# RWKV decode state update split over DVE and Pool, S5 readout on Pool, in a hybrid decoder trunk

**Profile.** How to read it: one execution, slowest core, us unless ns; L and a number is a source line. 1 busy time by engine, 2 the same in 40 slices (tenths; PEclk the granted TensorE clock), 3 DMA queues, 4 the chain that set the end, 5 groups by cost and what they waited for, 6 DMA issues and landing times.

```text
span 9642.0 us, 82623 instructions; the slowest of 8 cores (9584.3 to 9642.0 us)
## 1 busy us (share of the span) xinstructions
PE 4016.2 (42%) x17836; PEld 1996.9 (21%) x17836; DVE 4665.0 (48%) x11752; ACT 2250.5 (23%) x5677; POOL 271.9 (3%) x334
## 2 busy tenths in 40 slices
PE   1446344724463456245635553555356300031003
PEld 0123122312231223122312221222123200020001
DVE  6553655255526552655265426544553304921193
ACT  1332133113321332133213321331232200011000
POOL 0000000000000000000000000000000000000000
PEclk8657655765576558655865576567657655555555
DMA  2004200510051006100600160024003452064305
GB/s 49 12 11 66 38 14 9 80 40 14 10 86 21 10 10 96 29 9 10 101 11 10 17 109 9 10 31 77 9 10 55 72 21 18 10 102 24 22 0 88
DMA packets 431870, 341.84 MB, mean 35 GB/s; under 512 B 149536, under 2 KB 417568, under 8 KB 430624
## 3 DMA queue, kind: packets, MB, share of 16 engines
q0 software_dynamic: 268960, 272.65, 20.0%
q1 hardware_dynamic: 162432, 63.90, 4.4%
HBM read 591.45 MB, written 17.70 MB: 63 GB/s over the span
## 4 chain that ended last, share of the span: by engine, by line
PE 32%; DVE 30%; issue 15%; DMA 12%; ACT 10%; DVEq 1%; ACTq 0%; SPq 0%; POOL 0%; POOLq 0%
PE p_PF L321 26%; DVE scratch L321 23%; DMA scratch<-st_shift 6%; PE p_PHb L321 6%; ACT scratch L321 5%; ACT L321 2%; DMA scratch<-d 2%; ACT s_xnT L321 2%; DVE s_xnT L321 1%; DMA scratch<-s5w 1%; DVE s_tmpt L321 1%; DVE s_small L321 1%; DMA s_wring<-w_up 1%; DVEq L269 1%; DVE s_xn L321 1%
## 5 line engine op out<-in xcount | busy, mean ns | idle before, releaser
L321 PE MATMUL p_PF<-scratch 128*128 128x128 bf16 (+4 forms) x4512 | 1096.3, 332 | 1581.3 <-DVE scratch L321 1312.2
L321 DVE TENSOR_TENSOR scratch<-scratch 128x256 f32<-128x256 f32 (+4 forms) x1490 | 1143.1, 787 | 641.1 <-ACT scratch L321 458.4
L321 PE MATMUL p_PF<-s_xnT,s_wring 128*128 128x512 bf16 (+1 forms) x5120 | 1129.9, 390 | 370.6 <-DVE s_mixed L321 146.1
L321 ACT ACT_TABLE_LOAD x440 | 564.5, 1283 | 2445.3 <-DVE scratch L321 1857.4
L321 PEld LDWEIGHTS p_PF<-scratch 128*128 128x128 bf16 (+1 forms) x4512 | 538.4, 134 | 2049.2 <-issue 1957.1
L321 PE MATMUL p_PHb<-scratch 128*128 128x128 bf16 (+3 forms) x2528 | 691.9, 313 | 335.7 <-DVE scratch L321 228.8
L321 PEld LDWEIGHTS p_PF<-s_xnT,s_wring 128*128 128x128 bf16 x5120 | 515.8, 111 | 954.1 <-issue 587.2
L321 DVE TENSOR_TENSOR scratch<-p_PF,scratch 128x128 bf16<-128x128 f32 (+2 forms) x1014 | 297.7, 294 | 460.7 <-PE p_PF L321 310.7
L321 ACT CAST scratch<-p_PF 128x128 bf16<-128x128 f32 x1728 | 426.6, 268 | 360.4 <-PE p_PF L321 270.9
L321 ACT COPY scratch<-p_PF 128x128 bf16<-128x128 bf16 (+3 forms) x499 | 165.4, 332 | 1412.7 <-PE p_PF L321 509.0
L321 DVE TENSOR_TENSOR scratch<-scratch,p_PF 128x512 bf16<-128x512 f32 (+2 forms) x225 | 135.2, 601 | 633.0 <-PE p_PF L321 620.0
(11 more groups left out here) (150 smaller groups left out, 5719.0 us busy)
## 6 DMA issues: line engine op xcount, KB each, us to landing
s_wring<-w_up POOLq DMA_DIRECT2D x110, 1024.0 KB, 10.0
s_wring<-w_in POOLq DMA_DIRECT2D x50, 1024.0 KB, 15.5
s_wring<-w_down POOLq DMA_DIRECT2D x100, 512.0 KB, 6.6
scratch<-s5w SPq DMA_DIRECT2D x40, 512.0 KB
s_wring<-w_out POOLq DMA_DIRECT2D x20, 1024.0 KB, 8.4
s_wring<-w_gate POOLq DMA_DIRECT2D x20, 1024.0 KB, 13.5
s_h<-xp SPq DMA_DIRECT2D x4, 2048.0 KB
y_p<-s_h SPq DMA_DIRECT2D x4, 2048.0 KB
```

The costliest lines, as they stand in the source:

```text
L321: inst = getattr(self.eng[e], meth)(*args, **kw2)
```

**Starting point.**

| | before |
|---|---|
| time, median of 2 runs | 9688.6 us |
| profiled execution, its own time | 9643.02 us |
| its span, slowest core (core 6) | 9642.0 us |
| spans of the 8 cores | 9584.3 to 9642.0 us |
| DVE busy | 4665.0 us (48%) |
| PE busy | 4016.2 us (42%) |
| ACT busy | 2250.5 us (23%) |
| POOL busy | 271.9 us (3%) |
| chain that ended last | PE 32%, DVE 30%, issue 15%, DMA 12%, ACT 10%, POOL 0% |

**Computes.**

```python
# A: RWKV-7, matrix state s of 64x64 (i, j) per head and sequence
def step(s, inp):
    r_t, w_t, k_t, v_t, kk_t, a_t = inp
    s_kk = jnp.einsum('bhij,bhj->bhi', s, kk_t)
    s = (s * w_t[:, :, None, :]
         - s_kk[..., None] * (kk_t * a_t)[:, :, None, :]
         + v_t[..., None] * k_t[:, :, None, :])
    return s, jnp.einsum('bhij,bhj->bhi', s, r_t)
# C: S5, 16 groups of a 64-dim complex diagonal state
_, _, h_re, h_im = lax.associative_scan(_complex_linear_op, (a_re, a_im, bu_re, bu_im), axis=1)
y = (jnp.einsum('btgp,gcp->btgc', h_re, lp['s5_c_re'])
     - jnp.einsum('btgp,gcp->btgc', h_im, lp['s5_c_im']))
```

**Patch.** The six readout operations of each S5 tile are issued on Pool, in prompt and decode blocks. In the decode update, rows 0 to 41 of i stay on DVE and rows 42 to 63 have their seven elementwise operations per step on Pool; all reductions stay on DVE. Each part has tile objects of its own (state, temporary, `skk`, `Ys`). The state load is issued in two pieces behind the gather of `RW` instead of at the start of the mixer, and the state and `Ys` are stored in two pieces each.

```diff
-            k.tt(v3(gr), v3(t1), tcb, MUL)
-            k.tt(v3(gi), v3(t2), tsb, MUL)
-            k.tt(bur[:, 0:nt_], gr[:, 0:nt_], gi[:, 0:nt_], SUB)
-            k.tt(v3(gr), v3(t2), tcb, MUL)
-            k.tt(v3(gi), v3(t1), tsb, MUL)
-            k.tt(bui[:, 0:nt_], gr[:, 0:nt_], gi[:, 0:nt_], ADD)
+            RB = dbg.get("rb_eng", "pool")
+            k.tt(v3(gr), v3(t1), tcb, MUL, eng=RB)
+            k.tt(v3(gi), v3(t2), tsb, MUL, eng=RB)
+            k.tt(bur[:, 0:nt_], gr[:, 0:nt_], gi[:, 0:nt_], SUB, eng=RB)
+            k.tt(v3(gr), v3(t2), tcb, MUL, eng=RB)
+            k.tt(v3(gi), v3(t1), tsb, MUL, eng=RB)
+            k.tt(bui[:, 0:nt_], gr[:, 0:nt_], gi[:, 0:nt_], ADD, eng=RB)
...
-            k.dma("sp", S, I["st_wkv"][l])
...
-        S3 = S.re("p (i j) -> p i j", j=64)
-        T3 = tmp3.re("p (i j) -> p i j", j=64)
         k.tt(KKA, RW[:, :, 4, :], RW[:, :, 5, :], MUL)
-        bi = lambda v: v.un(1).bc([128, 64, 64])
-        bj = lambda v: v.un(2).bc([128, 64, 64])
+        ISPL = dbg.get("ispl", 42)
+        parts = []
+        for (i0, i1, eng) in ((0, ISPL, "dve"), (ISPL, 64, "pool")):
+            if i1 <= i0:
+                continue
+            ni = i1 - i0
+            S_ = T(S.ap[:, i0 * 64:i1 * 64].rearrange("p (i j) -> p i j", j=64), f"S_{eng}", scr=True)
+            T_ = T(tmp3.ap[:, i0 * 64:i1 * 64].rearrange("p (i j) -> p i j", j=64), f"T3_{eng}", scr=True)
+            k_ = T(skk.ap[:, i0:i1], f"skk_{eng}", scr=True)
+            Y_ = T(Ys.ap[:, :, i0:i1], f"Ys_{eng}", scr=True)
+            k.dma("sp", S_.re("p i j -> p (i j)"), I["st_wkv"][l][:, i0 * 64:i1 * 64])
+            parts.append((i0, i1, ni, eng, S_, T_, k_, Y_))
         for t in range(DEC_T):
-            k.tt(T3, S3, bi(RW[:, t, 4, :]), MUL)
-            k.op("dve", "tensor_reduce", out=skk, in_=T3, axis=AX.X, op=ADD)
-            k.tt(S3, S3, bi(RW[:, t, 1, :]), MUL)
-            k.tt(T3, bj(skk), bi(KKA[:, t, :]), MUL)
-            k.tt(S3, S3, T3, SUB)
-            k.tt(T3, bj(RW[:, t, 3, :]), bi(RW[:, t, 2, :]), MUL)
-            k.tt(S3, S3, T3, ADD)
-            k.tt(T3, S3, bi(RW[:, t, 0, :]), MUL)
-            k.op("dve", "tensor_reduce", out=Ys[:, t, :], in_=T3, axis=AX.X, op=ADD)
-        k.dma("sp", O["o_wkv_s"][l], S, is_output=True)
-        k.dma("sp", D2[l], Ys.re("p t i -> p (t i)"))
+            for (i0, i1, ni, eng, S_, T_, k_, Y_) in parts:
+                bi = lambda v: v.un(1).bc([128, ni, 64])
+                bj = lambda v: v.un(2).bc([128, ni, 64])
+                k.tt(T_, S_, bi(RW[:, t, 4, :]), MUL, eng=eng)
+                k.op("dve", "tensor_reduce", out=k_, in_=T_, axis=AX.X, op=ADD)
+                k.tt(S_, S_, bi(RW[:, t, 1, :]), MUL, eng=eng)
+                k.tt(T_, bj(k_), bi(KKA[:, t, :]), MUL, eng=eng)
+                k.tt(S_, S_, T_, SUB, eng=eng)
+                k.tt(T_, bj(RW[:, t, 3, i0:i1]), bi(RW[:, t, 2, :]), MUL, eng=eng)
+                k.tt(S_, S_, T_, ADD, eng=eng)
+                k.tt(T_, S_, bi(RW[:, t, 0, :]), MUL, eng=eng)
+                k.op("dve", "tensor_reduce", out=Y_[:, t, :], in_=T_, axis=AX.X, op=ADD)
+        for (i0, i1, ni, eng, S_, T_, k_, Y_) in parts:
+            k.dma("sp", O["o_wkv_s"][l][:, i0 * 64:i1 * 64], S_.re("p i j -> p (i j)"), is_output=True)
...
+        for (i0, i1, ni, eng, S_, T_, k_, Y_) in parts:
+            k.dma("sp", D2[l].re("p (t i) -> p t i", t=8)[:, :, i0:i1], Y_)
```

More of the change, by code:

```diff
@@ L1192, in mixer_a @@
+        for (i0, i1, ni, eng, S_, T_, k_, Y_) in parts:
+            k.dma("sp", O["o_wkv_s"][l][:, i0 * 64:i1 * 64], S_.re("p i j -> p (i j)"), is_output=True)
+        Ysd = [p_[7] for p_ in parts]
+        for (i0, i1, ni, eng, S_, T_, k_, Y_) in parts:
+            k.dma("sp", D2[l].re("p (t i) -> p t i", t=8)[:, :, i0:i1], Y_)
         for b in range(SB_PER):
```

**Effect.** The edit cost 3.7% of the run time.

| | before | after |
|---|---|---|
| time, median | 9656.24 us (10 runs) | 10001.86 us (11 runs) |
| lowest, highest | 9614.48, 9755.26 | 9968.25, 10125.15 |
| ratio | 1 | 1.037, 95% interval 1.0319 to 1.0421 |
| profiled execution, span | 9642.0 us | 9986.5 us (core 2) |
| DVE busy | 4665.0 us | 4472.2 us |

The kernel became slower by 346 us. The ratio compares only executions in which no half of the chip ran slow, so it is not exactly that of the two medians. DVE lost 193 us of busy time and Pool gained 932 us. The first fence is the profile page after, busy times and chain; the second is its Pool groups (busy us, mean ns | idle before).

The account below looks back on a forecast made before the run. The prediction took DVE as the limit where the change acts. It summed 9688.6+230+27+72+50+35 (base, prompt readout, decode pairs, decode steps, engine holds, load and stores) to about 10100 us, range 9900 to 10330.

Parts of the forecast that it names:

- The readout only changes engine: S5 readout of a tile pair: moved to Pool, nothing runs beside it, since both tiles reach it together and buffers are reused.
- Pool takes twice DVE's time: Elementwise operations on Pool: estimated at twice DVE, between a floor of DVE's own 0.60 us and a ceiling of 3.3 us.
- 7.2 us more per pair: S5 readout in prompt blocks: twelve operations on Pool cost 7.2 us more per pair, +230 us over 32 pairs.
- The eight decode pairs: S5 readout in decode: eight pairs at 0.28 us an operation, +27 us.
- the sum of 44.3 us a step: Decode update: 26.1+3.0+15.2=44.3 us a step against 39.8, with DVE standing behind Pool's dependent operations; +72 us.
- half of a possible further 6 for engines holding each other up: Decode steps: two Pool operations overlapping DVE might hold it up while they read, another 97 us; half counted, +50.
- The state load, priced at 13 us a layer: Decode: formerly hidden 2 MB load now follows the gather, 13 us a layer at about 160 GB/s; with split stores +35.
- The other side, Pool at DVE's rate, about 9650 us: Rival: readout costs nothing, decode step falls to 36.7 us, about 9650 us, no change; chance of within 2% 0.09.

**Why the prediction was right.**

The prediction was 10100 us, in a range of 9900 to 10330; the kernel took 10001.86 us, 346 us over the 9656.24 of before. The forecast rise was 411 us, on the 9688.6 us that the two executions known then gave. So of the 98 us between forecast and result 32 lie in that base and 66 in the terms.

**The main cause.** The S5 readout went from DVE to a Pool that takes twice as long, with little for DVE to do beside it: in the traced pair the twelve operations of 128x512 took 14.91 us in place of 7.3, and DVE then stood waiting for 14.75 us in place of 5.43. With this part of the change alone the kernel took 1.027 times the time of before (1.0215 to 1.0324), three quarters of the loss. The decode split alone took 1.0121 times (1.0077 to 1.0165). Their product, 1.039, is the loss measured (1.037, 1.0319 to 1.0421).

**"The readout only changes engine": right in the main.** It was argued that both tiles of a pair reach the readout together and that the next pair needs their buffers, so that nothing of DVE's could fill the time. DVE stood idle from 180.1 to 194.8 us in the traced pair. The two tiles do not quite reach it together: Pool began at 172.5, while DVE still had its last scans and small operations to do until 180.1.

**"Pool takes twice DVE's time": right.** No row showed it; it was an estimate. Pool took 1.24 us for 512 elements against DVE's 0.60, and 3.02 for 1408 against the 1.52 that DVE's rows give for as many, 2.1 and 2.0 times. The Trainium skill (GPSIMD Engine Reference, section 3.1) states 1.96 for an fp32 add of 2048 elements; the trace agrees.

**"7.2 us more per pair": close, two terms missing.** The fronts of the pairs moved apart by 6.6 us on average in the first stage, over 32 pairs 210 us where 230 were forecast. In the pair taken apart, the readout cost 7.6, 2.3 came back since Pool begins while DVE still has scans and small operations to do, and 2.0 were lost on the matmuls behind, which ran about half the time at 1.2 GHz where they had been at 2.4 (mean granted clock 0.77 in place of 0.98). That the two missing terms nearly cancel was not foreseen. The eight decode pairs, forecast at +27, took 1.9 us more each (14.5 in place of 12.7), +15: the 0.28 us counted per operation is its whole duration, while on DVE two in a row take 0.48 and the next starts 0.40 after the first.

**Decode: the sum of 44.3 us a step, and half of a possible further 6 for engines holding each other up.** Measured 48.4 against 40.4, 16 times 8.05 is +129 us, where 72 + 50 were forecast. DVE's in-order wait for Pool's five dependent operations was as priced (five operations in 15.10 against 15.2). The hold is real: DVE's own part with the first small reduction ended 31.5 us into the step, against the 27.6 that its operations need alone. That is 3.9 us a step, a little over the half counted. The full 6 did not come because the first of Pool's two early operations ran beside DVE's first reduction, which kept its 2.95 us. The half was counted as a hedge, without seeing this, so its fit is luck.

**The state load, priced at 13 us a layer: wrong.** It was priced as 2 MB at 160 GB/s, all of it behind the gather (the load of `RW`, which DVE awaits anyway). Both steps failed. With only this load moved behind the gather, all 2 MB were there within 8.8 us of the issue (some 240 GB/s, an estimate from the two), and 4.3 of these passed before the gather had released DVE. DVE waited 7.8 us for the load in both layers together, where 26 were forecast, and the kernel took 0.9997 times the time of before (0.9963 to 1.0031, too wide to tell by itself). The 160 GB/s were means over slices of 38.6 us, not the rate of one load. In the trace of the change DVE waited 4.5 us in all: in the first decode layer the load's two pieces were issued from 8301.93 us on, the gather released DVE at 8305.71, and DVE then waited 2.3 us more. The split stores did cost some time: from the last reduction to the first row behind the stores DVE took 36.5 us against 30.7 in the first decode layer. Load and stores together come to about 16 us, where 35 were forecast.

**The sum.** Read from the traces, the terms are 210 + 15 + 129 + 16 = 370 us, where 230 + 27 + 122 + 35 were forecast. The ratio measured leaves +308 to +407. No term was low by more than the 7 us of decode; the others were all high.

**The other side, Pool at DVE's rate, about 9650 us:** ruled out by the 1.24 us. (With steps of 36.7 and its own 35 us for load and stores, its sum would have been 9674.) What was not forecast is that a better order would not have made this decode split pay either: with DVE's wait for Pool taken away by reordering alone, a step still took 41.4 us against 40.4 and the kernel took 1.0021 times the time of before (0.9976 to 1.0067), since DVE's two-operand operations and Pool's took turns: 4.58 us on average for DVE's, 2.95 when unhindered, and 5.50 for Pool's, 3.02 when alone. Had that been free overlap, the step would have been 29.5 us. So moving this kind of work to Pool loses twice here: Pool is slower, and what its two-operand operations do beside DVE's is taken from DVE.

**What to carry to other kernels.**

Before work moves to an idle engine, look at what runs beside it: if the old engine only waits for the result, the move costs the difference of their rates, however idle the new one was. Two engines share a dependent loop only as well as their operations really overlap; an average that grows as soon as they run side by side (2.95 to 4.58 us) shows that they take turns, and reordering does not give that time back. Place an engine's operation that waits for another engine behind all work that it could do first, since it holds up everything issued after it. A transfer's price is its own rate less what it overlaps, not a mean over a stretch in which little else moved.

**What the runs showed of the hardware.**

Elementwise fp32 operations with two operands in SBUF take turns on DVE and Pool, whole operations at a time: a DVE operation on 128x1, 0.22 us before, took 1.05 us beside Pool's 1.24 us ones, and with seven of each in a decode step the step took 41.4 us, the sum of both (7 x 2.87 + 7 x 3.02 = 41.2). Reductions over 2688 elements, with one operand, took 2.95 us with or without Pool. The Trainium skill (SBUF — State Buffer, section Who interferes with whom) states both, an exclusive hold for two-input operations against Pool operations that read SBUF, and none for reductions; the traces agree. I had not expected the hold to weigh most on the smallest operations: with half of the readout on Pool, DVE's four tiny state updates and its last scans were what delayed it.

TensorE's granted clock is part of the bill of a longer wait. In the traced pair TensorE stood still for 3.9 us in the middle of Pool's longer readout, where before it had matmuls from 179.15 us on without such a gap. The stretch behind the readout then had a granted clock of 0.77 on average in place of 0.98 and was 2.0 us longer.
